# Moving the second layer's modulation blocks into the first layer's MLP, and reordering the projections of a two-layer encoder kernel

## The chip, the cores and the metric

The kernel runs on one core of a Trainium2 chip. The metric is device microseconds of one execution; several executions were timed and their median is quoted. The core's engines are PE (TensorE, matrix products), DVE (VectorE), ACT (ScalarE), POOL (GpSimd) and SP (SyncE, which here only issues DMAs); each runs its own list of instructions in order, and they hand work to each other through semaphores.

## The reference, cut to what matters

Two layers, one batch, 512 tokens of width 1024, all in float32:

```python
c_act = silu(c)
for l in range(2):
    mod = c_act @ w_ada[l] + b_ada[l]                 # 6144 numbers
    sh_a, sc_a, g_a, sh_m, sc_m, g_m = split(mod, 6)
    h = x * (1 + sc_a) + sh_a
    a_q, a_k, a_v, b_cq, b_ckv, b_kr, c_q, c_k, c_v = split(h @ w_in[l])
    y = concat(dilated_mixture(a_q, a_k, a_v), mla(b_cq, b_ckv, b_kr),
               axial_gqa(c_q, c_k, c_v)) @ w_o[l]
    x = layer_norm(ALPHA * x + (1 + g_a) * y)
    h = x * (1 + sc_m) + sh_m
    x = layer_norm(ALPHA * x + (1 + g_m) * (square(relu(h @ w1[l])) @ w2[l]))
```

`axial_gqa` normalises its q and k per head and rotates them (rope). `mla` normalises the compressed b_cq and b_ckv and multiplies them by small matrices `w_uq` and `w_ukv`. The modulation `mod` depends only on `c`, so it can be formed at any time before its use.

## The kernel before, in words

**Products.** Every float32 operand is split into a high part (`_hi`, by ACT) and a low part (`_lo`, the difference, by DVE), and each product is three matmuls (`three`, L1507 to L1509). Weights come as slabs of 128 rows through a ring of eight slots (`slab_raw`, `slab_hi`, `slab_lo`; SP issues them at L370 in the loop over `CHUNKS`): a slot is loaded again when PE has used the slab that lay in it (`slab_free`).

**A layer.** Six chunks of `w_in` are worked through, eight slabs each: C_QA, C_QKV, B_CQ (384 columns), B_CKV (288), A_V (256), A_QK (512). Between B_CKV and A_V stand PE's transposes `tc` (L1639, the four column tiles of C's q, `cst`) and `tk` (L1648, C's k and the normalised `cq`); after A_V stand the transposes `tkv` (L1658, of `ckv` and its rotary part), then the job `ad0`, A_QK, and the three small products `uq`, `uk`, `bv`, then `ad1` and `ad2`, then the attention of 16 heads, the output projection (`w_o`, slabs 48 to 63), and the MLP in eight groups of 512 hidden columns. `rope_tile` (L1045 to L1063, DVE) rotates one of the four token tiles of `cst`; two tiles stand between the splits of B_CKV and two behind them. PSUM has eight banks; `free_after` makes PE wait, before a job, until all that stood before the job ahead of it is evacuated.

**Modulation.** The 6144 numbers of a layer are 12 blocks of 512 columns: 0 and 1 shift, 2 and 3 scale, 4 and 5 gate of the attention, 6 to 11 the same of the MLP. SP loads a block in two halves of 1 MB (`ada_load`, L351) into the two halves of `ada_w`; a half is loaded again only when DVE has used it (`ada_half`). DVE takes eight multiply-adds per block (`ada_piece`, L940, one per 128 rows of `w_ada`), PE sums over the partitions with a matrix of ones (`mod_cols`, L1479, for a column form; L1624 and L1790 for a gate), ACT moves the result. Blocks 0 to 3 of the first layer come in the setup. In each layer, blocks 4 to 9 are formed among the projections (table `ADA_LOADS` for SP, `ada(n, k)` between the splits for DVE; jobs `ad0`, `ad1`, `ad2` on PE), blocks 10 and 11 in the first two steps of the MLP, and in the first layer four more steps of the MLP form blocks 0 to 3 of the next.

**An MLP step** (`mlp_step` on each engine): PE multiplies by `w1` for the next group (96 matmuls), then by the two halves of `w2` for this group (48 each), the summing matmuls ahead of the second half. DVE's order is: low parts of `w1` slots 4 to 7, the block's eight pieces, low parts of `w2` slots 0 to 3, square of the relu in four parts (L1288 to L1290), low parts of `w2` slots 4 to 7, `add_up` (L1315), low parts of the next `w1` slots 0 to 3, `add_up`. In the first steps POOL applies the gain and shift of the norm to `X` (`affine_part`).

Of the kernel before, what the change touches and what calls it, by code (L numbers as in the profile page):

```python
# [28 lines left out]
DEPTH = 2  # L29
P = 128  # L30
# [22 lines left out]
OWN = NBLK - AHEAD  # L53


ADA_LOADS = {7: [0], 8: [1], 13: [2], 17: [3], 24: [4], 26: [5], 38: [6], 42: [7], 47: [8], 49: [9], 52: [10],
# [3 lines left out]
LATE = NBLK - AHEAD - NOW  # L60

JOBS = [("lnp", 8, 0), ("lnq", 8, 0), ("cqa", 4, 0), ("cqkv", 4, 0), ("bcq", 4, 0), ("bckv", 4, 0),
# [3 lines left out]
JOB = {name: i for i, (name, _, _) in enumerate(JOBS)}  # L66

READY = {"lnp": 8, "lnq": 8, "tc": 4, "tk": 4, "tkv": 3, "uq": 4, "uk": 2, "bv": 4, "lnr": 8, "lns": 8}
A_PRE = sum(a for _, a, _ in JOBS)
D_PRE = sum(d for _, _, d in JOBS)  # L70
A_LAYER = A_PRE + 4 * (GROUPS - 1) + LATE + AHEAD
# [29 lines left out]
def block_in_step(l, gm):  # L101

    return NOW + gm if gm < LATE else NBLK - AHEAD + gm - LATE if l < DEPTH - 1 and gm < LATE + AHEAD else None


def a_before(name):
    return sum(a for _, a, _ in JOBS[:JOB[name]])

# [9 lines left out]
def trunk(nc, t_in, out, scratch):  # L118
# [3 lines left out]
    with ExitStack() as ctx:  # L122
# [15 lines left out]
        mod_a = keep("mod_a", [P, 16])  # L138
        mod_m = keep("mod_m", [P, 16])
# [61 lines left out]
        ckv = over("ckv", [P, TT, 288], 0)  # L201
# [35 lines left out]
        SETS = {"lnp": LOW, "lnq": LOW, "wo0": ODD, "wo1": EVEN, "lnr": ODD, "lns": ODD, "w1": EVEN}  # L237

        def banks(job):
            name = JOBS[job][0]  # L240
            return SETS[name] if name in SETS else LOW if job % 2 else HIGH

# [101 lines left out]
        def _(sp):  # L344
# [27 lines left out]
            for l in range(DEPTH):  # L372
                for i in range(PRE):
# [15 lines left out]
                    for n in ADA_LOADS.get(i, ()):  # L389
                        wait_apart(sp, ada_half, l * 2 * NBLK + (2 * AHEAD + n - 1))  # L390
                        ada_load(l, slice(512 * (AHEAD + n // 2), 512 * (AHEAD + n // 2) + 512), n % 2)
                    if i == 55:
# [6 lines left out]
                        wait_apart(sp, ada_half, l * 2 * NBLK + 2 * (AHEAD + NOW))  # L399
# [15 lines left out]
                def w2_slabs(g, at, slot):  # L415
                    for j in range(2):
                        for f in range(4):
                            slab(slot + 4 * j + f, t_in["w2"][l, bass.ds(g * 512 + f * P, P), 512 * j:512 * j + 512],
                                 at + 4 * j + f)
# [3 lines left out]
                def group_slabs(gm, block=None):  # L423
                    w1_slabs(gm + 1, l * SLABS + gm * 16 + (PRE + 8 + 1), 0)
                    if block is not None:
                        lay, at, col = block
                        for half in range(2):
                            wait_apart(sp, ada_half, at + half)
                            ada_load(lay, col, half)
                    w2_slabs(gm, l * SLABS + gm * 16 + (PRE + 16 + 1), 0)  # L430

                for gm in range(LATE):
                    n = AHEAD + NOW + gm
                    group_slabs(gm, (l, l * 2 * NBLK + 2 * n - 1, slice(512 * n, 512 * n + 512)))
                with sp.Fori(0, AHEAD // 2) as it:
                    for u in range(2):
                        b = it * 2 + u
                        group_slabs(it * 2 + (LATE + u), None if l == DEPTH - 1 else
                                    (l + 1, l * 2 * NBLK + b * 2 + (2 * NBLK - 1), bass.ds(b * 512, 512)))
                group_slabs(GROUPS - 2)  # L440
                w2_slabs(GROUPS - 1, l * SLABS + (SLABS - 8 + 1), 0)
# [146 lines left out]
        def _(act):  # L588
# [3 lines left out]
            for b in range(AHEAD):  # L592
                act.wait_ge(mod_ready, b + 1)
                act.activation(mod_a[:, 4 * b:4 * b + 4], bank[b][:, 0:4], ACT.Copy,
                               bias=float(b >= 2)).then_inc(setup_act, 1)
# [7 lines left out]
            for l in range(DEPTH):  # L603
# [59 lines left out]
                def ada_evac(job, n):  # L663

                    for b in range(2):
                        act.wait_ge(mod_ready, l * NBLK + AHEAD + n + b + 1)
                        src = banks(JOB[job])[b]
                        if n == 0:
                            evac(gate[:, 0, 512 * b:512 * b + 512], src[:, :], bias=1.0)
                        else:  # L670
                            c = 4 * (n - 2 + b)
                            evac(mod_m[:, c:c + 4], src[:, 0:4], bias=float(n == 4))


# [24 lines left out]
                act.wait_ge(evac_act, l * A_LAYER + a_before("bcq"))  # L699
# [10 lines left out]
                act.wait_ge(evac_act, l * A_LAYER + a_before("bckv"))  # L710
# [5 lines left out]
                for t in range(TT):  # L716
                    act.wait_ge(brstd_done, l * 8 + t + 1)
                    act.activation(cq[:, t, :], cq[:, t, :], ACT.Copy, scale=rms[:, t, 10:11]).then_inc(cq_scaled, 1)
                for k in range(6):
# [3 lines left out]
                for t in range(TT):  # L723
                    evac(ckv[:, t, :], banks(JOB["bckv"])[t][:, 0:RKV + ROPE])
                for b in range(4):
                    act.wait_ge(bank_ready, l * B_LAYER + ready_before("tc") + b + 1)
                    evac(qC[:, b, :], banks(JOB["tc"])[b][:, :])
# [1191 lines left out]
```

## Time and profile before

| what | value |
|---|---|
| median of 3 runs | 1396.7 us (1396.67 to 1399.14) |
| the profiled execution | 1397.01 us, of which the span of the trace is 1395.3 us |
| granted TensorE clock, mean | 0.986 of full speed |
| PE busy | 1323.5 us, 95% of the span |
| DVE / ACT / POOL busy | 983.5 / 605.6 / 327.0 us |
| share of the chain that ended last | PE 69%, DVE 11%, ACT 6%, DMA 6%, POOL 5% |

Times in the views are microseconds from the start of the span. The first layer's projections begin at 43.6, its attention at 185.56, its MLP steps at about 379; the second layer's projections begin at about 714, its attention at 854.27, its MLP steps at about 1052. An engine's idle time counts only where another engine, in the end PE, waits for it.

### The profile page before, as it was taken

The page shows a single profiled execution, that of the slowest core. Times are in us where ns is not written, and L with a number is a line of the kernel's source. Part 1 is how long each engine was busy: PE and PEld are TensorE (multiplying, and loading weights), DVE is VectorE, ACT ScalarE, POOL GpSimd, SP SyncE. Part 2 cuts the span into 40 slices and gives each one's busy share as a digit, 9 for nine tenths or more (in the row PEclk, how much of TensorE's full clock was granted, in tenths as well). Part 3 has the DMA queues.
Part 4 walks back from the last instruction along what each step waited for, and adds up shares of the span by engine and source line. Part 5 has one row for each costly group of instructions (what it writes and reads, how often), then busy time and mean ns, then how long its engine had stood idle before and what let it go on. Part 6 is the DMA issues. An engine that isn't in the chain of part 4 may idle for free.

```text
span 1395.3 us, 19894 instructions
## 1 busy us (share of the span) xinstructions
PE 1323.5 (95%) x6888; PEld 1117.9 (80%) x6888; DVE 983.5 (70%) x1668; ACT 605.6 (43%) x1260; POOL 327.0 (23%) x427
## 2 busy tenths in 40 slices
PE   4998999999999999999999899899999999999995
PEld 2898778788988888888879787678898888888884
DVE  6668779975688565755775887999377954534577
ACT  0446478971632223222254546798253232222321
POOL 0014046651324000000030403967040700000005
PEclk9999999999999999999999999999999999999998
DMA  8854500003344442443236362000225432233322
GB/s 292 298 202 150 198 27 1 28 8 114 112 137 159 151 157 93 158 156 92 83 112 245 125 223 93 1 28 1 91 81 177 151 98 94 96 98 98 98 96 93
DMA packets 88165, 164.54 MB, mean 118 GB/s; under 512 B 8024, under 2 KB 18648, under 8 KB 88080
## 3 DMA queue, kind: packets, MB, share of 16 engines
q1 hardware_dynamic: 87408, 161.08, 35.0%
q10 hardware_dynamic: 672, 2.36, 0.5%
q8 instruction: 50, 0.82, 0.2%
q14 instruction: 35, 0.29, 0.1%
HBM read 159.21 MB, written 4.19 MB: 117 GB/s over the span
## 4 chain that ended last, share of the span: by engine, by line
PE 69%; DVE 11%; ACT 6%; DMA 6%; POOL 5%; issue 3%; SPq 0%; POOLq 0%; ACTq 0%; DVEq 0%
PE bank L1507 21%; PE bank L1508 21%; PE bank L1509 21%; DMA slab_raw<-in_w_in 3%; PE bank L1725 2%; DVE pt_lo L1180 1%; DMA ada_w<-in_w_ada 1%; POOL prob L538 1%; DVE ada_sum L940 1%; DVE smax L1167 1%; PE bank L1538 1%; PE bank L1479 1%; ACT slab_hi L608 1%; ACT pt_hi L824 1%; DVE stats L1220 1%
## 5 line engine op out<-in xcount | busy, mean ns | idle before, releaser
L1507 PE MATMUL bank<-hT_hi,slab_hi 128*128 128x512 f32 (+1 forms) x640 | 236.0, 369 | 2.4 <-ACT kB L757 2.4
L1509 PE MATMUL bank<-hT_hi,slab_lo 128*128 128x512 f32 (+1 forms) x640 | 235.4, 368 | 0.0
L1508 PE MATMUL bank<-hT_lo,slab_hi 128*128 128x512 f32 (+1 forms) x640 | 235.4, 368 | 0.0
L1282 DVE TENSOR_TENSOR slab_lo<-slab_raw,slab_hi 128x512 fp32r<-128x512 f32 x240 | 172.2, 769 | 66.4 <-ACT slab_hi L882 44.2
L1507 PE MATMUL bank<-slab_hi,h_hi 128*128 128x512 f32 x512 | 201.5, 394 | 0.2 <-DVE slab_lo L1282 0.2
L1509 PE MATMUL bank<-slab_hi,h_lo 128*128 128x512 f32 x512 | 199.3, 389 | 0.0
L1508 PE MATMUL bank<-slab_lo,h_hi 128*128 128x512 f32 x512 | 199.3, 389 | 0.0
L1507 PE MATMUL bank<-slab_hi,hT_hi 128*128 128x384 f32 (+3 forms) x448 | 153.7, 343 | 8.5 <-DVE slab_lo L984 4.7
L500 POOL TENSOR_SCALAR mv<-mv 128x1 f32<-128x1 f32 x16 | 5.5, 346 | 639.0 <-DVE mv L1228 638.3
L984 DVE TENSOR_TENSOR slab_lo<-slab_raw,slab_hi 128x512 fp32r<-128x512 f32 (+3 forms) x144 | 83.3, 586 | 101.7 <-ACT slab_hi L608 101.4
L1508 PE MATMUL bank<-slab_lo,hT_hi 128*128 128x384 f32 (+3 forms) x448 | 151.5, 338 | 0.0
L1509 PE MATMUL bank<-slab_hi,hT_lo 128*128 128x384 f32 (+3 forms) x448 | 151.4, 338 | 0.0
L1507 PEld LDWEIGHTS bank<-hT_hi,slab_hi 128*128 128x128 f32 x640 | 120.6, 188 | 23.9 <-ACT kB L757 4.1
L1509 PEld LDWEIGHTS bank<-hT_hi,slab_lo 128*128 128x128 f32 x640 | 120.6, 188 | 20.1
L1508 PEld LDWEIGHTS bank<-hT_lo,slab_hi 128*128 128x128 f32 x640 | 120.7, 189 | 19.9
L940 DVE SCALAR_TENSOR_TENSOR ada_sum<-ada_w,c_col,ada_sum 128x512 f32<-128x512 f32 x168 | 127.7, 760 | 11.6 <-DMA ada_w<-in_w_ada 7.6
L608 ACT ACTIVATE slab_hi<-slab_raw 128x512 fp32r<-128x512 f32 (+3 forms) x144 | 74.2, 547 | 128.1 <-DMA slab_raw<-in_w_o 68.7
L1507 PEld LDWEIGHTS bank<-slab_hi,h_hi 128*128 128x128 f32 x512 | 96.1, 188 | 21.4 <-issue 1.9
L1508 PEld LDWEIGHTS bank<-slab_lo,h_hi 128*128 128x128 f32 x512 | 96.1, 188 | 20.7 <-issue 1.0
L1509 PEld LDWEIGHTS bank<-slab_hi,h_lo 128*128 128x128 f32 x512 | 96.1, 188 | 20.1
L1315 DVE TENSOR_TENSOR acc<-bank,acc 128x512 f32<-128x512 f32 x96 | 59.6, 682 | 72.8 <-PE bank L1509 72.8
L537 POOL TENSOR_TENSOR smax<-smax,mone 128x1 f32<-128x1 f32 x112 | 66.1, 590 | 148.3 <-ACT prob L815 148.1
(199 smaller groups left out, 2558.1 us busy)
## 6 DMA issues: line engine op xcount, KB each, us to landing
slab_raw<-in_w SPq DMA_DIRECT2D x256, 256.0 KB, 2.7
ada_w<-in_w_ada SPq DMA_DIRECT2D x48, 1024.0 KB, 5.9
slab_raw<-in_w_in SPq DMA_DIRECT2D x48, 192.0 KB, 5.3
slab_raw<-in_w_o SPq DMA_DIRECT2D x32, 256.0 KB, 2.7
slab_raw<-in_w_in SPq DMA_DIRECT2D x16, 256.0 KB, 3.4
band<-bias_rows SPq DMA_DIRECT2D x8, 448.0 KB, 3.2
slab_raw<-in_w_in SPq DMA_DIRECT2D x16, 144.0 KB, 4.7
X<-in_x SPq DMA_DIRECT2D x1, 2048.0 KB, 9.6
```

The lines of the kernel that those rows point to most:

```text
L537: after(step(pool.tensor_tensor(smax[:, u % 4, 2:3], smax[:, u % 4, 1:2], mone[:, 0:1], ALU.pow)))
L538: pool.tensor_scalar(p, p, smax[:, u % 4, 2:3], 1.0, ALU.mult, ALU.mult).then_inc(normed, 1)
L608: act.activation(slab_hi[:, slot, 0:width], slab_raw[:, slot, 0:width], ACT.Copy).then_inc(slab_hi_done, 1)
L824: act.activation(pt_hi[:, half % 2, :, (u % 2) * P:(u % 2) * P + P], t_bank(u)[:, :].rearrange("p (k q) -> p k q", k=TT), ACT.Copy).then_i ...
L940: return dve.scalar_tensor_tensor(out=dst, in0=ada_w[:, k // 4, k % 4, :], scalar=c_col[:, 1, k:k + 1], in1=ada_b[:, :] if k == 0 else dst ...
L984: dve.tensor_tensor(slab_lo[:, slot, 0:width], slab_raw[:, slot, 0:width], f32(slab_hi[:, slot, 0:width]), ALU.subtract).then_inc(slab_lo_ ...
L1282: dve.tensor_tensor(slab_lo[:, slot, :], slab_raw[:, slot, :], f32(slab_hi[:, slot, :]), ALU.subtract).then_inc(slab_lo_done, 1)
L1315: dve.tensor_tensor(dst, set_[t][:, :], dst, ALU.add).then_inc(evac_dve, 1)
L1507: pe.matmul(dst, a_hi, w_hi, start=first, stop=False)
L1508: pe.matmul(dst, a_hi, w_lo, start=False, stop=False)
L1509: return pe.matmul(dst, a_lo, w_hi, start=False, stop=last)
L1725: ins = pe.transpose(t_bank(u)[:, k * P:(k + 1) * P], prob[:, u % 4, k * P:(k + 1) * P], ident[:, :])
```

## The change

1. The second layer's blocks 4 to 11 are no longer formed in the second layer's projections: in the first layer's MLP, each of the first six steps now forms two blocks in place of one. Step 0 forms the layer's own gates 10 and 11; step 1 the next layer's gates 4 and 5; steps 2 to 5 its blocks 0 and 1, 2 and 3, 6 and 7, 8 and 9. In the second layer only step 0 forms blocks (10 and 11).
2. In the first layer, blocks 4 to 9 stay among the projections, but the loads of blocks 7 to 9 move from slabs 38 to 55 to slabs 50 to 55 of the list. `ad0` becomes `gates_job` ahead of `tc`, `ad1` and `ad2` become `mods_job`, with no wait for evacuations between its four blocks.
3. A_V moves ahead of `tc`, and `tkv` behind A_QK. Two of the four `rope_tile` calls move among A_V's splits. DVE takes two of `tc`'s four evacuations. The rotary part of `ckv` gets a tile of its own.
4. `tk`, A_QK, `tkv`, `uq`, `bv` wait bank by bank (`bank_free`) in place of `free_after`.

```diff
-ADA_LOADS = {7: [0], 8: [1], 13: [2], 17: [3], 24: [4], 26: [5], 38: [6], 42: [7], 47: [8], 49: [9], 52: [10],
+ADA_LOADS = {7: [0], 8: [1], 13: [2], 17: [3], 24: [4], 26: [5], 50: [6], 51: [7], 52: [8], 53: [9], 54: [10],
              55: [11]}
-                    for n in ADA_LOADS.get(i, ()):
-                        wait_apart(sp, ada_half, l * 2 * NBLK + (2 * AHEAD + n - 1))
+                    for n in ADA_LOADS.get(i, ()) if l == 0 else ():
+                        sp.wait_ge(ada_half, 2 * AHEAD + n - 1)
...
+                    for half in range(2):
+                        wait_apart(sp, ada_half, at * 2 + (half - 1))
+                        ada_load(lay, cols[0], half)
+                    for half in range(2):
+                        w2_slabs(gm, base, (2 * half, 2 * half + 1))
+                        wait_apart(sp, ada_half, at * 2 + (half + 1))
+                        ada_load(lay, cols[1], half)
+                    w2_slabs(gm, base, range(4, 8))
...
+                for k in range(5, 8):
                     split(40 + k, 512)
+                for k in range(6):
+                    split(48 + k, 512)
+                slab_job_done(A_QK)
+                for b in range(4):
+                    evac(qkA[:, b, :], banks(JOB["aqk"])[b][:, :], scale=SC_A if b < 2 else 1.0)
...
                 for k in range(8):
                     split(32 + k, 256)
-                    ada(2, k)
+                    if k in (3, 6):
+                        rope_tile(k // 3 + 1)
...
+                def split_and_ada(k):
+                    split(48 + k, 512)
+                    if l == 0:
+                        for n in range(3 * k, 3 * k + 3):
+                            ada(3 + n // 8, n % 8)
+                if l == 0:
+                    for k in range(8):
+                        ada(2, k)
                 for k in range(4):
+                    split_and_ada(k)
...
                     for k in range(4, 8):
                         split_at(k, base_at + (PRE + 8 + k + 1))
                     if block is not None:
-                        ada_next(block)
+                        ada_next(block, 0)
                     for k in range(4):
                         split_at(k, base_at + (PRE + 16 + k + 1))
+                    if block is not None:
+                        ada_next(block, 1)
                     for f in range(4):
                         square_relu(1 - u, f, relu_at + f + 1)
...
+                def bank_free(job, b):
+                    prev = CHAIN[CHAIN.index(job) - 2]
+                    if b < len(EVICTS[prev]):
+                        nth = EVICTS[prev][:b + 1].count(EVICTS[prev][b])
+                        if EVICTS[prev][b] == "A":
+                            pe.wait_ge(evac_act, a_at(l, prev) + nth)
+                        else:
+                            pe.wait_ge(evac_dve, l * D_LAYER + d_before(prev) + nth)
...
                 chunk_job("bckv", B_CKV, 288)
+                chunk_job("av", A_V, 256)
                 free_after("tc")
-                for b in range(4):
+                if l == 0:
+                    gates_job()
+                for b in (2, 3, 0, 1):
...
                     if mod is not None:
-                        pe.wait_ge(ada_half, mod * 2 + 2)
-                        if wide:
...
+                        for v in range(2):
+                            pe.wait_ge(ada_half, mod * 2 + (2 * v + 2))
+                            if wide:
+                                pe.matmul(h1_set[3 - v][:, :], ones[:, :], ada_sum[:, v, :], start=True, stop=True
+                                          ).then_inc(mod_ready, 1)
+                            else:
+                                mod_cols(h1_set[3], ada_sum[:, v, :], 4 * v)
```

How the order moves on three engines. First PE in the second layer, around the end of B_CKV (288 columns wide; A_V is the one of 256, A_QK the one of 512). Before:

```order
L1508 MATMUL bank<-slab_lo,hT_hi 128x288
L1509 MATMUL bank<-slab_hi,hT_lo 128x288
L1639 MATMUL bank<-ident,cst 128x128 x16
L1648 MATMUL bank<-ident,cst 128x128 x4
L1648 MATMUL bank<-ident,cq 128x128 x12
L1507 MATMUL bank<-slab_hi,hT_hi 128x256
```

And now:

```order
L1559 MATMUL bank<-slab_lo,hT_hi 128x256
L1560 MATMUL bank<-slab_hi,hT_lo 128x256
L1697 MATMUL bank<-ident,cst 128x128 x16
L1706 MATMUL bank<-ident,cst 128x128 x4
L1706 MATMUL bank<-ident,cq 128x128 x12
L1558 MATMUL bank<-hT_hi,slab_hi 128x512
```

The transposes of `cst` stood right behind B_CKV; now the whole of A_V stands between, and A_QK follows them.

Second, SP in the first layer, from the last slabs of A_QK to the end of the first half of `w_o` (`ada_w` rows are the 1 MB halves). Before:

```order
L370 DMA slab_raw<-in_w_in 128x512 x3
L351 DMA ada_w<-in_w_ada 128x4x512
L370 DMA slab_raw<-in_w_in 128x512 x5
L351 DMA ada_w<-in_w_ada 128x4x512
L353 DMA ada_b<-in_b_ada 1x512
L370 DMA slab_raw<-in_w_o 128x512 x2
L351 DMA ada_w<-in_w_ada 128x4x512
L370 DMA slab_raw<-in_w_o 128x512 x3
L351 DMA ada_w<-in_w_ada 128x4x512
```

And now:

```order
L377 DMA slab_raw<-in_w_in 128x512 x8
L377 DMA slab_raw<-in_w_o 128x512 x3
L358 DMA ada_w<-in_w_ada 128x4x512
L360 DMA ada_b<-in_b_ada 1x512
L377 DMA slab_raw<-in_w_o 128x512
L358 DMA ada_w<-in_w_ada 128x4x512
L377 DMA slab_raw<-in_w_o 128x512
L358 DMA ada_w<-in_w_ada 128x4x512
L360 DMA ada_b<-in_b_ada 1x512
L377 DMA slab_raw<-in_w_o 128x512
L358 DMA ada_w<-in_w_ada 128x4x512
```

The six last halves, spread over the slabs 38 to 55, now alternate with single `w_o` slabs, so that each of these slabs stands behind a load that waits for DVE.

Third, DVE in step 0 of the first layer's MLP (`slab_lo` are the low parts of slabs, `sqr`, `h_hi` and `h_lo` the squared relu). Before:

```order
L1282 TENSOR_TENSOR slab_lo<-slab_raw,slab_hi 128x512 x4
L940 SCALAR_TENSOR_TENSOR ada_sum<-ada_w,c_col,ada_b 128x512
L940 SCALAR_TENSOR_TENSOR ada_sum<-ada_w,c_col,ada_sum 128x512 x7
L1282 TENSOR_TENSOR slab_lo<-slab_raw,slab_hi 128x512 x4
L1288 TENSOR_TENSOR sqr<-relu 128x512
```

And now:

```order
L1325 TENSOR_TENSOR slab_lo<-slab_raw,slab_hi 128x512 x4
L968 SCALAR_TENSOR_TENSOR ada_sum<-ada_w,c_col,ada_b 128x512
L968 SCALAR_TENSOR_TENSOR ada_sum<-ada_w,c_col,ada_sum 128x512 x7
L1325 TENSOR_TENSOR slab_lo<-slab_raw,slab_hi 128x512 x4
L968 SCALAR_TENSOR_TENSOR ada_sum<-ada_w,c_col,ada_b 128x512
L968 SCALAR_TENSOR_TENSOR ada_sum<-ada_w,c_col,ada_sum 128x512 x7
L1331 TENSOR_TENSOR sqr<-relu 128x512
```

A second block's eight pieces stand between the low parts of the `w2` slabs and the squares.

## Rows read from the trace of the kernel before

**Rows 1.** The page: its head, and PE's share of the span.

```profile
span 1395.3 us, 19894 instructions
PE 1323.5 (95%) x6888; PEld 1117.9 (80%) x6888; DVE 983.5 (70%) x1668; ACT 605.6 (43%) x1260; POOL 327.0 (23%) x427
```

**Rows 2.** Groups by line, PE, 714 to 855; columns: busy, mean ns, idle before and releasers.

```profile
L1507 PE MATMUL bank<-slab_hi,hT_hi 128*128 128x384 f32 (+2 forms) x160 | 51.7, 323 | 5.7 <-DVE slab_lo L984 2.3 <-issue 1.7 <-DVE hT_lo L994 1.3
...
L1639 PE MATMUL bank<-ident,cst 128*128 128x128 f32 x16 | 3.7, 398 | 4.7 <-DVE cst L1063 4.7
```

**Rows 3.** Timeline, PE, second layer: start, duration, instruction, [idle before and releaser].

```profile
786.17 0.38 PE L1639 MATMUL bank<-ident,cst 128*128 128x128 f32 x2
...
797.34 0.36 PE L1507 MATMUL bank<-slab_hi,hT_hi 128*128 128x256 f32 x1
...
808.94 1.47 PE L1658 MATMUL bank<-ident,ckv 128*128 128x128 f32 x12
810.40 1.98 PE L1624 MATMUL bank<-ada_sum,ones 128*128 128x512 f32 x4
813.60 0.50 PE L1507 MATMUL bank<-hT_hi,slab_hi 128*128 128x512 f32 x1 [1.21 <-ACT kB L757]
...
849.27 4.74 PE L1479 MATMUL bank<-ones,ada_sum 128*128 128x1 f32 x32
854.27 0.79 PE L1712 MATMUL bank<-k_hi,q_hi 128*128 128x512 f32 x1 [0.26 <-ACT mod_m L612]
```

**Rows 4.** Windows: engines' busy time, then granted PE clock, DMA share, GB/s.

```profile
791.00:796.00 5.00, 4.38 (x21) 4.38 (x22) 5.00 (x11) 2.85 (x5) 0.00 (x0) 0.50 0.00 2
```

**Rows 5.** Timeline, DVE, second layer, the last work ahead of the first scores.

```profile
852.51 0.68 DVE L1148 TENSOR_TENSOR q_hi<-qC,q_hi 64x512 fp32r<-64x512 f32 x1
```

**Rows 6.** One tile's view: `ada_w`, 132 to 168; then `slab_raw`, 515 to 520.

```profile
DMA to landing us min/median/max: 5.2/5.8/6.7
...
DMA to landing us min/median/max: 6.9/8.0/9.1
```

**Rows 7.** Timeline, first layer: DVE, then PE at the first score.

```profile
172.54 1.54 DVE L940 SCALAR_TENSOR_TENSOR ada_sum<-ada_w,c_col,ada_sum 128x512 f32<-128x512 f32 x2 [2.84 <-DMA ada_w<-in_w_ada]
...
185.56 0.79 PE L1712 MATMUL bank<-k_hi,q_hi 128*128 128x512 f32 x1 [0.26 <-ACT mod_m L612]
```

**Rows 8.** Timeline, PE, first layer's MLP: the summing matmuls and the next ones.

```profile
411.65 1.02 PE L1790 MATMUL bank<-ada_sum,ones 128*128 128x512 f32 x2
...
412.74 0.40 PE L1508 MATMUL bank<-slab_lo,h_hi 128*128 128x512 f32 x1
412.97 0.40 PE L1509 MATMUL bank<-slab_hi,h_lo 128*128 128x512 f32 x1
...
500.50 0.95 PE L1479 MATMUL bank<-ones,ada_sum 128*128 128x1 f32 x8
...
501.63 0.40 PE L1508 MATMUL bank<-slab_lo,h_hi 128*128 128x512 f32 x1
```

**Rows 9.** Timeline, DVE, first layer's MLP, steps 0, 1 and 3.

```profile
390.17 5.54 DVE L940 SCALAR_TENSOR_TENSOR ada_sum<-ada_w,c_col,ada_sum 128x512 f32<-128x512 f32 x7
395.63 2.49 DVE L1282 TENSOR_TENSOR slab_lo<-slab_raw,slab_hi 128x512 fp32r<-128x512 f32 x4
401.59 0.69 DVE L1288 TENSOR_TENSOR sqr<-relu 128x512 f32<-128x512 f32 x1 [3.48 <-ACT relu L886]
...
408.76 5.77 DVE L1282 TENSOR_TENSOR slab_lo<-slab_raw,slab_hi 128x512 fp32r<-128x512 f32 x4
...
446.02 0.69 DVE L1288 TENSOR_TENSOR sqr<-relu 128x512 f32<-128x512 f32 x1 [3.38 <-ACT relu L886]
...
535.00 0.69 DVE L1288 TENSOR_TENSOR sqr<-relu 128x512 f32<-128x512 f32 x1 [5.50 <-ACT relu L886]
```

**Rows 10.** Timeline, POOL, first layer's MLP: first and last of its 16 operations on `X`.

```profile
409.28 3.00 POOL L489 TENSOR_TENSOR X<-X,lnrow 128x512 f32<-128x512 f32 x2 [38.06 <-DVE h_lo L1290]
...
431.57 3.32 POOL L492 TENSOR_TENSOR X<-X,lnrow 128x512 f32<-128x512 f32 x2
```

More of the change, by code:

```diff
@@ L98, with a_at, relus_at @@
           for m, h in HEADS]
[L101 to L107, printed above, removed]
+def a_at(l, name):
+    return l * A_FIRST + sum(a for n, a, _ in JOBS[:JOB[name]] if l == 0 or n not in FIRST_LAYER_ONLY)
+def relus_at(l, gm):
+    mods = min(gm, 2) * WIDE + max(gm - 2, 0) if l == 0 else min(gm, 1) * WIDE
+    return a_at(l, "w1") + 4 + 4 * gm + mods
 def d_before(name):
@@ L413, in w1_slabs, with w2_slabs @@
                         slab(slot + k, t_in["w1"][l, k * P:(k + 1) * P, bass.ds(g * 512, 512)], at + k)
[L415 to L419, printed above, removed]
+                def w2_slabs(g, at, slots):
+                    for slot in slots:
+                        slab(slot, t_in["w2"][l, bass.ds(g * 512 + slot % 4 * P, P),
+                                              512 * (slot // 4):512 * (slot // 4) + 512], at + slot)
@@ L421, in _, with group_slabs @@
                 w1_slabs(0, l * SLABS + PRE + 1, 0)
-                def group_slabs(gm, block=None):
+                def group_slabs(gm, lay=None, at=None, cols=None):
+                    base = l * SLABS + gm * 16 + (PRE + 16 + 1)
                     w1_slabs(gm + 1, l * SLABS + gm * 16 + (PRE + 8 + 1), 0)
[L425 to L430, printed above, removed]
@@ L1093, in _ @@
                 dve.tensor_tensor(kr, t1, t2, ALU.add).then_inc(kr_roped, 1)
+                for k in range(2):
+                    split(40 + k, 512)
+                for b in range(2, 4):
+                    dve.wait_ge(bank_ready, l * B_LAYER + ready_before("tc") + b - 1)
+                    dve.tensor_copy(qC[:, b, :], banks(JOB["tc"])[b][:, :]).then_inc(evac_dve, 1)
+                for k in range(2, 5):
+                    split(40 + k, 512)
                 for b in range(3):
@@ L1127, in _ @@
                 step(ins)
+                for k in range(6, 8):
+                    split_and_ada(k)
                 def v_src(i):
@@ L1649, in _ @@
                     ins.then_inc(bank_ready, 1)
-                chunk_job("av", A_V, 256)
-                free_after("tkv")
+                for k in range(8):
+                    slab_ready(l * SLABS + 8 * A_QK + k + 1)
+                    for c in range(4):
+                        if k == 0:
+                            bank_free("aqk", c)
+                        ins = three(banks(JOB["aqk"])[c][:, :], slab_hi[:, k, c * P:(c + 1) * P],
+                                    slab_lo[:, k, c * P:(c + 1) * P], hT_hi[:, k, :], hT_lo[:, k, :], k == 0, k == 7)
+                    ins.then_inc(slab_free, 1)
                 pe.wait_ge(kr_roped, l + 1)
                 for b in range(3):
+                    bank_free("tkv", b)
                     for t in range(TT):
```

348 lines of the change are left out of this document (172 added, 176 removed), and 4 rows, old and new, of the table JOBS.

## The prediction

> **What bounds the kernel now.** I read the page first: PE is busy for 1323.5 of 1395.3 us [rows 1], so only some 72 us can be won without taking matmuls away, and every other engine counts only where PE waits for it. The groups by line, cut to the second layer's projections, name the waits: 4.7 us ahead of the transposes of `cst` (for DVE's rope) and 2.3 us for low parts of slabs that DVE had not made [rows 2]. The timeline shows what lies around them: from the end of B_CKV (786.17) to the first A_V matmul (797.34) 11.17 us pass for 32 transposes [rows 3], of which those after the wait run at a granted clock of 0.50, the 1.2 GHz level [rows 4]. The first layer shows the same pattern, not listed. The MLP steps have no PE wait of over 0.2 us; there DVE has spare time instead, 3.4 to 5.5 us a step while it waits for the relu [rows 9]. So the change takes DVE and SP work from a stage where PE waits and puts it where PE does not. What decides is whether the spare time there holds it.
>
> **Second layer's projections: what is removed.** 48 pieces of about 0.77 us (1.54 for two [rows 7]) leave DVE here, and twelve loads of 1 MB leave SP's queue; no slab stands behind a load that waits for DVE any more.
> - Transposes: two rope tiles now run beside A_V, which keeps PE busy for 11.6 us (797.34 to 808.94 before). With no wait ahead I expect no fall of the clock; at full clock twelve transposes take 1.47 us (0.122 each), so 32 take 3.9: 11.17 - 3.9 = 7.3 us won [rows 3]. If the clock falls all the same, 3.9 less.
> - `ad0` and the wait for `kB` behind it, 810.40 to 813.60, go: 3.2 us [rows 3].
> - `ad1` and `ad2` go, but between 849.27 and the first score at 854.27 DVE must still prepare k and q, which ends at 852.51 + 0.68 = 853.19 [rows 5]: only 1.1 us of the 5.0 are won. What is late next is that preparation.
> - The waits for low parts: 2.3 us [rows 2].
>
> Sum -13.9 us; bounds -10.0 (clock falls) and -15.5 (1.3 us of waits for `hT_lo` [rows 2] and 0.3 for ACT go too).
>
> **First layer's projections.** PE could win the same on the transposes, but before the attention it needs blocks 4 to 9, which DVE still makes here. In the old trace the last pieces start at 172.54, after 2.84 us of waiting for their load, and the first score comes at 185.56 [rows 7]. In the new order SP issues half 6 only behind the third `w_o` slab and once DVE has used block 6's first half; by the old durations A_QK starts at about 134.4, DVE finishes `u_lo` at about 143 and those four pieces at 146. From there the halves go one by one: a load lands 5.2 to 6.7 us after issue, median 5.8 [rows 6]; then four pieces and a split or two take 3.8; then the next load into that half may start. Half 6 lands at 151.8 and is used by 155.6, half 8 lands at 161.4 and is used by 165.2. Then DVE has 12 pieces (9.1), 4 splits (2.6), `ckvT_lo` (1.4) and the rotary part of `uq` (4.1): 182.4; then k and q (2.1): 184.5. On the way slab 53 stands behind half 8 in SP's queue, ACT's evacuation of A_QK behind that slab, and `uq` waits some 3 us, all inside the same time. I take the first score at 185.1, -0.5 us; bounds -4 (no load waited for) and +2.5 (6.7 us each). So the reordering gains nearly nothing here: a wait for rope becomes a wait for the last block.
>
> **First layer's MLP: what is added.**
> - Six more blocks are summed on PE. A gate delays the next matmuls by 412.74 - 411.65 - 0.23 = 0.86 us, a column block by 501.63 - 500.50 - 0.23 = 0.90 [rows 8]. Nothing hides it: 6 x 0.88 = +5.3 us.
> - Step 0. DVE's first block ends at 395.63 as before [rows 9]. SP holds `w2` slots 2 and 3 behind the second block's first half, which it may issue once four pieces are done, at 392.5; the half lands after 5.8, the slabs about 0.8 later each, and DVE has their low parts at about 401.1. Eight pieces (6.24, by 5.54 for seven) end at 407.3; the squares (401.59 to 408.76, 7.17) at 414.5 instead of 408.76. The low part of slot 4 follows, at 1.44 us where POOL works on `X` (four took 5.77 there, 2.49 elsewhere [rows 9]). It is there at about 415.5; PE wants it when both gates are through, at 411.65 + 1.72 = 413.4. Stall +2.1 us.
> - Step 1. DVE comes out of step 0 some 5 us late, and POOL's 25.6 us (409.28 to 434.89 [rows 10]) begin as much later, so the first pieces meet it again. The same walk: pieces to 445.1, low parts of slots 2 and 3 at 450.5, second pieces to 456.7, squares to 463.9, slot 4 at 464.6, where PE asks at 460.9. Stall +3.7 us. Both together +5.8, bounds +1.5 (slots 2 and 3 land at once) and +8.
> - Steps 2 to 5. Without POOL the slack of 5.5 us [rows 9] must take 6.24 and about 3 of waiting for slots 2 and 3; slot 4 is then ready 33.5 to 34.9 us into the step, and PE asks for it at 34.5. I take +1.0 for the four; bounds 0 and +6.
>
> **Second layer's MLP.** Step 0 has the second gate and the chain of step 0 above: +2.1 us (bounds +0.5, +2.5). The gate itself only comes from step 1, which is shorter by as much.
>
> **Sum.** -13.9 - 0.5 + 5.3 + 5.8 + 1.0 + 2.1 = -0.2 us against the profiled execution (1397.01), so 1396.8; the median lies 0.3 below it: **1396.5**. All low ends together give -12, all high ends +14.
>
> **A rule against the trace.** How soon a 1 MB half lands decides five of these terms. The rows show 5.2 to 6.7 us for single halves, and up to 9.1 for a slab behind two of them [rows 6]. The Trainium skill ("DMA: Bandwidth & Descriptors", section "Anatomy of one DMA — SWDGE (gpsimd) path") gives a fixed part of about 2 us plus the bytes at 436 GB/s, for another issuing engine; that would be an estimated 4.4 us, and the trace does not agree. By the page's figure each of the stalls would be about 1.4 us shorter and the sum near -7 us.
>
> **Rivals.**
> - *DVE and SP keep up* (faster): halves alone land at the low end, 5.2, the slabs behind them are ready sooner, or PE finds slot 4 in time by other slack. Then steps 0 and 1 stall about 1 us each, steps 2 to 5 and the second layer's step 0 not at all, and -13.9 - 1.5 + 5.3 + 2 = -8.1: 1388.6 us. For it: the old steps show no wait on PE at all. Against it: the walk through DVE's order is mostly its own busy time. The page's rule above works in this direction. Chance 0.33.
> - *Every step falls behind* (slower): the second block's halves share the queue with the first block's second half and four slabs, and land as late as the slabs behind two halves do (up to 9.1 us [rows 6]). It decides as soon as the second half lands more than about 2 us after 22 us into the step, because slot 4 has only about a microsecond to spare. Then steps 2 to 5 stall 2.5 us each: +9, 1405.5 us. For it: SP's queue is in order, and DVE's chain is nearly as long as the step. Against it: at the median landing of 5.8 us the walk still leaves slot 4 in time, or nearly so. Chance 0.20.
> - *The first layer gains as the second does*: the loads come earlier than I walked, and PE starts the attention at about 178: another -7, 1389.5 us. Against it: the 12 pieces and splits behind half 8 are DVE's own time. Chance 0.07.
> - The forecast has 0.40, and a range of its own of 1392 to 1401.
>
> **How the numbers follow.** About 0.2% (2.8 us) is what a measurement of this kernel can tell from no change. The forecast lies inside that band with 0.6 of its 0.40, and to either side with 0.2 each; the first and third rivals are faster, but for a tenth, the second slower. So faster 0.42, same 0.30, slower 0.28. The range 1388.5 to 1405.5 reaches to both large rivals and leaves out the rest of their tails.
>
> **What would show it.** Right: in the second layer no wait of the `cst` transposes and a clock of 1.00 there, from the end of A_V to A_QK about 4 us, and about 12 us less from the end of B_CKV to the first score; in the first layer a first score within 2 us of 185.6, with DVE waiting for `ada_w` ahead of it and PE idle ahead of the summing matmuls; PE waits for `slab_lo` of the second `w2` half in steps 0 and 1; steps 2 to 5 longer by 0.9 to 1.2 us each. Wrong: a first score in the first layer below 181, or steps 0 and 1 without a wait, or steps 2 to 5 longer by over 2 us.

## The result, and the profile after

The changed kernel takes 1389.3 us (median of 4 runs, 1388.6 to 1390.0) where the one before takes 1396.8 (1396.7 to 1399.1): a ratio of 0.9939 with a 95% interval of 0.9927 to 0.9952, so 7.5 us less. The forecast was 1396.5; the measured time lies next to the first rival's (1388.6), though not by that rival's terms, as the part on the prediction shows. The profiled execution took 1388.87 us, 8.1 less than the profiled one of before, with a mean granted clock of 0.988 (0.986). Its page, which answers to [rows 1]:

```profile
span 1387.1 us, 19960 instructions
PE 1317.0 (95%) x6888; PEld 1113.3 (80%) x6888; DVE 992.6 (72%) x1673; ACT 602.3 (43%) x1258; POOL 329.2 (24%) x427
```

The two spans cut into stages, at PE's rows for the first scores of each layer (185.56 and 854.27 before, 181.21 and 844.20 now), the transposes of `X` behind each attention (348.62, 1021.26; 344.27, 1012.07) and the second layer's first matmul with `w_in` (715.14; 721.09):

| stage | before | now | measured | forecast |
|---|---|---|---|---|
| to the first layer's first score | 185.56 | 181.21 | -4.35 | -0.5 |
| first layer's attention and `w_o` | 163.06 | 163.06 | 0 | 0 |
| first layer's MLP | 366.52 | 376.82 | +10.30 | +12.1 |
| second layer's projections | 139.13 | 123.11 | -16.02 | -13.9 |
| second layer's attention and `w_o` | 166.99 | 167.87 | +0.88 | 0 |
| second layer's MLP, to the end | 374.04 | 375.03 | +0.99 | +2.1 |
| sum | 1395.3 | 1387.1 | -8.20 | -0.2 |

The stretch that lost blocks is the second layer's projections: six of them (4 to 9) and no others stood there before. Second layer, timeline of PE from the first transposes of `cst` to the first score, now (before: [rows 3]), and the window of those transposes (before: [rows 4]):

```profile
799.74 1.91 PE L1697 MATMUL bank<-ident,cst 128*128 128x128 f32 x16
801.48 0.60 PE L1706 MATMUL bank<-ident,cst 128*128 128x128 f32 x4
801.92 1.47 PE L1706 MATMUL bank<-ident,cq 128*128 128x128 f32 x12
803.15 0.47 PE L1558 MATMUL bank<-hT_hi,slab_hi 128*128 128x512 f32 x1
...
844.20 0.77 PE L1773 MATMUL bank<-k_hi,q_hi 128*128 128x512 f32 x1 [3.90 <-DVE q_hi L1191]
```

```profile
799.70:803.10 3.40, 3.40 (x33) 3.40 (x32) 1.98 (x3) 3.06 (x8) 0.00 (x0) 1.00 0.52 151
```

No wait, a clock of 1.00, and 803.15 - 799.74 = 3.41 us for what took 11.17. What is late next is the preparation of k and q, as forecast: 3.90 us.

First layer, timeline of PE, now (before: [rows 7]): the wait ahead of `uq` for ACT's evacuation of A_QK, the last summing matmuls, the first score.

```profile
159.49 0.47 PE L1558 MATMUL bank<-cqT_hi,u_hi 128*128 128x512 f32 x1 [4.25 <-ACT qkA L632]
...
179.01 1.87 PE L1521 MATMUL bank<-ones,ada_sum 128*128 128x1 f32 x8 [1.24 <-DVE ada_sum L968]
181.21 0.79 PE L1773 MATMUL bank<-k_hi,q_hi 128*128 128x512 f32 x1 [0.34 <-ACT mods L632]
```

DVE's timeline beside it (first piece behind `u_lo`, the two waits for loads, the last pieces), SP's issue of half 6 (SPq is SP's DMA queue), and the landings of the `ada_w` halves from 132 to 182 (before: [rows 6]):

```profile
140.55 0.75 DVE L968 SCALAR_TENSOR_TENSOR ada_sum<-ada_w,c_col,ada_b 128x512 f32<-128x512 f32 x1
...
148.83 0.75 DVE L968 SCALAR_TENSOR_TENSOR ada_sum<-ada_w,c_col,ada_b 128x512 f32<-128x512 f32 x1 [1.35 <-DMA ada_b<-in_b_ada]
...
157.66 0.75 DVE L968 SCALAR_TENSOR_TENSOR ada_sum<-ada_w,c_col,ada_b 128x512 f32<-128x512 f32 x1 [1.54 <-DMA ada_b<-in_b_ada]
...
176.63 2.32 DVE L968 SCALAR_TENSOR_TENSOR ada_sum<-ada_w,c_col,ada_sum 128x512 f32<-128x512 f32 x3
```

```profile
143.69 0.38 SPq L358 DMA_DIRECT2D ada_w<-in_w_ada  x1
```

```profile
DMA to landing us min/median/max: 4.9/5.0/5.2
```

First layer's MLP, timeline of PE, now (before: [rows 8]): the summing matmuls of steps 0 to 3 and the two stalls behind them.

```profile
407.38 1.88 PE L1852 MATMUL bank<-ada_sum,ones 128*128 128x512 f32 x4
410.00 0.47 PE L1558 MATMUL bank<-slab_hi,h_hi 128*128 128x512 f32 x1 [0.75 <-DVE slab_lo L1325]
...
455.49 1.98 PE L1852 MATMUL bank<-ada_sum,ones 128*128 128x512 f32 x4 [1.69 <-ACT relu L914]
459.13 0.47 PE L1558 MATMUL bank<-slab_hi,h_hi 128*128 128x512 f32 x1 [1.66 <-ACT slab_hi L922]
...
502.74 1.84 PE L1521 MATMUL bank<-ones,ada_sum 128*128 128x1 f32 x16
...
548.11 1.84 PE L1521 MATMUL bank<-ones,ada_sum 128*128 128x1 f32 x16
```

Step 0 stalls 0.75 us, step 1 1.69 + 1.66 = 3.35 us. Steps 2 to 5 have no wait; each takes 548.11 - 502.74 = 45.37 us, 0.90 more than before (44.47). DVE in steps 0 and 1 (before: [rows 9]):

```profile
409.17 5.79 DVE L1325 TENSOR_TENSOR slab_lo<-slab_raw,slab_hi 128x512 fp32r<-128x512 f32 x4
414.89 2.47 DVE L1358 TENSOR_TENSOR acc<-bank,acc 128x512 f32<-128x512 f32 x4
...
432.89 7.36 DVE L968 SCALAR_TENSOR_TENSOR ada_sum<-ada_w,c_col,ada_sum 128x512 f32<-128x512 f32 x7
443.66 1.32 DVE L1325 TENSOR_TENSOR slab_lo<-slab_raw,slab_hi 128x512 fp32r<-128x512 f32 x2 [2.21 <-ACT slab_hi L910]
445.68 5.54 DVE L968 SCALAR_TENSOR_TENSOR ada_sum<-ada_w,c_col,ada_sum 128x512 f32<-128x512 f32 x7
...
458.30 2.49 DVE L1325 TENSOR_TENSOR slab_lo<-slab_raw,slab_hi 128x512 fp32r<-128x512 f32 x4
460.71 2.48 DVE L1358 TENSOR_TENSOR acc<-bank,acc 128x512 f32<-128x512 f32 x4
```

While POOL works on `X` (409.7 to 435.7 now), four low parts take 5.79 instead of 2.49 us; the additions from PSUM take 2.47 either way. Step 1's pieces begin beside POOL and end behind it: the seven of the row above take 7.36 instead of 5.54. The Trainium skill ("SBUF — State Buffer", section "SBUF: two separate sides") says that VectorE and GpSimd share one pair of ports, which a VectorE operation with two SBUF inputs locks against a GpSimd operation that reads SBUF, and the other way round. The trace agrees: the low parts have both inputs in SBUF and are slowed, the additions have one in PSUM and are not.

### The profile page after: what moved, and what is told of

Read it like the earlier page. It is cut to its first block, busy times and chain, and to the rows that moved or that the text cites. A ratio compares the mean times of both kernels' runs of the same rounds, so it can differ in the third digit from the quotient of the medians.

```text
span 1387.1 us, 19960 instructions
## 1 busy us (share of the span) xinstructions
PE 1317.0 (95%) x6888; PEld 1113.3 (80%) x6888; DVE 992.6 (72%) x1673; ACT 602.3 (43%) x1258; POOL 329.2 (24%) x427
## 4 chain that ended last, share of the span: by engine, by line
PE 64%; DVE 17%; DMA 6%; ACT 5%; POOL 4%; issue 3%; SPq 1%; POOLq 0%; ACTq 0%; DVEq 0%
PE bank L1558 20%; PE bank L1559 20%; PE bank L1560 20%; DVE ada_sum L968 4%; PE bank L1786 2%; DMA slab_raw<-in_w_in 2%; DVE pt_lo L1223 1%; DVE smax L1210 1%; DMA slab_raw<-in_w 1%; PE bank L1589 1%; DVE slab_lo L1325 1%; DVE h_lo L1333 1%; DVE sqr L1331 1%; POOL prob L558 1%; ACT pt_hi L851 1%
## 5 line engine op out<-in xcount | busy, mean ns | idle before, releaser
L1325 DVE TENSOR_TENSOR slab_lo<-slab_raw,slab_hi 128x512 fp32r<-128x512 f32 x240 | 176.2, 781 | 82.4 <-ACT slab_hi L910 60.1
```

The source lines that it names most:

```text
L1325: dve.tensor_tensor(slab_lo[:, slot, :], slab_raw[:, slot, :], f32(slab_hi[:, slot, :]), ALU.subtract).then_inc(slab_lo_done, 1)
```

## The experiments

All medians stand against runs of the kernel before on the same chip: 1396.85 us for the first four, 1397.0 for the others; the changed kernel's median is 1389.3. The edits are cut to what matters; lines that only keep counts in step are left out.

**Half of the second block left out.** In each MLP step:

```
-for k in range(KT):
+for k in range(KT) if v == 0 else (0, 3, 4, 7):
```

> Leaves out four of the eight pieces of the second block of each MLP step (the sums are then incomplete); loads, summing matmuls and evacuations stay. Theory (the stalls of step 0 and 1 are DVE's own time for the second block, PE's price is the summing matmuls): DVE is 3.1 us earlier behind each second block, so the stalls of 0.75 us in step 0, of 1.69 and 1.66 us in step 1 and of 0.97 us in the second layer's step 0 fall to nothing or to 0.3; steps 2 to 5 stay at 45.37 us each; total about -4.8: 1384.5. Rival (the stalls come from SP's queue, the second half of the w2 slots that lands behind a half block): stalls unchanged within 0.5 us, total 1389. Second rival (steps 2 to 5 are longer because of DVE, not because of the matmuls): these fall by 0.9 each, total 1381.

Measured: 1383.0 us, ratio 0.9894 (0.9867 to 0.992). The first layer's MLP takes 372.33 us instead of 376.82, the second layer's from `X` to the end 1.1 less. The gates of step 1 follow those of step 0 (408.91) after 45.37 us, without a wait, where the changed kernel needs 455.49 - 407.38 = 48.11:

```profile
454.28 1.88 PE L1852 MATMUL bank<-ada_sum,ones 128*128 128x512 f32 x4
```

So the stalls are DVE's own time for the second block, and steps 2 to 5 keep their 45.37 us: there PE pays for the summing matmuls, not for a wait.

**Step 1's two blocks moved to step 6.** SP, DVE, ACT and PE each lose the blocks in step 1 and get them in step 6; in step 6 DVE's work on `acc` and `X` (`base_tile`, one token tile of a loop that stood ahead of the squares) moves behind them:

```
-mlp_step(1, 1, BUSY, relus_at(l, 1), NEXT_AT if l < DEPTH - 1 else None)
+mlp_step(1, 1, BUSY, relus_at(l, 1))
...
+ada_next(NEXT_AT + 8, 0)
 for k in range(4):
     split_at(k, base_at + (PRE + 16 + k + 1))
+ada_next(NEXT_AT + 8, 1)
-for t in range(TT):
-    base_tile(t)
 for f in range(4):
     square_relu(1, f, relu_at + f + 1)
 for k in range(4, 8):
     split_at(k, base_at + (PRE + 16 + k + 1))
+for t in range(2):
+    base_tile(t)
...
```

> First layer's MLP: the two blocks of step 1 are formed in step 6, which had none; there the scaling of acc by the gate and its addition to X stand behind the squares instead of ahead of them, to make room. Theory (step 1 stalls because DVE has a second block there while POOL slows its pieces down to 9.1 us for eight): step 1 gets shorter by the two gates, 1.8 us, and by its stalls of 1.69 and 1.66 us; step 6 gets longer by 1.8 us and by 0 to 1.4 us of new waits; total -2 to -3.3: 1386.5. Rival 1 (POOL and the low parts alone make DVE late in step 1): over 2 us of waits stay there, total 1388 to 1390. Rival 2 (step 6 has no room either): a stall of over 2 us in step 6 or in the last group, total 1388 to 1392.

Measured: 1384.8 us, ratio 0.9903 (0.988 to 0.9926). The MLP takes 372.55 us, 4.3 less. Step 1 has no wait, nor has step 6, where even a stall of 0.28 us is gone:

```profile
680.36 1.88 PE L1865 MATMUL bank<-ada_sum,ones 128*128 128x512 f32 x4
```

POOL's work alone does not stall step 1, and two blocks alone do not stall steps 2 to 6. So step 1's stalls need its blocks; that they need POOL's work as well fits the slower rows above, but no run moves that work alone. Step 0 keeps its stall (0.91 here).

**Transposes ahead of A_V again.** The heart of it, in PE's order (with ACT's and DVE's evacuations to fit):

```
 chunk_job("bckv", B_CKV, 288)
-chunk_job("av", A_V, 256)
 free_after("tc")
...
+chunk_job("av", A_V, 256)
 for k in range(8):
     slab_ready(l * SLABS + 8 * A_QK + k + 1)
```

> Undoes one part of the change: the transposes of the grouped heads' q and k stand behind B_CKV again, ahead of A_V, in both layers (evacuations and low parts in the same order; waits by bank and the moved blocks stay). Theory (A_V hides DVE's rope): in the second layer PE waits for rope again, the transposes run in part at a granted clock of 0.50, and the 32 transposes take about 11 us instead of 3.4, so the way from the layer's start to its first score grows from 123.1 to about 131; in the first layer the last A_QK slabs come about 5.5 us later to DVE, its blocks start so much later, and the first score moves from 181.2 to about 186.5. Total about +13: 1402. Rival 1 (the two blocks taken out were what made DVE late): rope is in time without A_V, the second layer's transposes keep a clock of 1.00 and take under 6 us, first score within 2.5 us of 123.1, total 1389 to 1394. Rival 2 (the end of the first layer's projections is set by its loads alone): first layer unchanged within 1 us, total about 1397.

Measured: 1410.2 us, ratio 1.008 (1.0055 to 1.0105). The second layer's way to its first score takes 133.54 us instead of 123.11. Timeline of PE there, and the window of the last transposes:

```profile
801.38 0.33 PE L1685 MATMUL bank<-ident,cst 128*128 128x128 f32 x1 [0.69 <-DVE cst L1090]
808.17 3.03 PE L1685 MATMUL bank<-ident,cst 128*128 128x128 f32 x13 [6.46 <-DVE cst L1090]
```

```profile
809.00:814.00 5.00, 5.00 (x26) 5.00 (x25) 1.78 (x4) 2.68 (x5) 0.00 (x0) 0.50 0.00 0
```

So with this order of DVE's it is A_V that hides rope, though no block burdens DVE here any more, and with the wait the clock of 0.50 (the 1.2 GHz level) is back. The total is 8 us above the expected 1402. In the second layer the loss is 2.5 us more than I expected, because DVE's last two rope tiles still stand among A_V's low parts, later than before the change: the transposes take 814.20 - 800.31 = 13.9 us, not 11. DVE, from B_CKV's last low part (the first of the five in the row) to the end of the last tile:

```profile
795.99 1.79 DVE L1009 TENSOR_TENSOR slab_lo<-slab_raw,slab_hi 128x288 fp32r<-128x288 f32 x5
...
807.29 0.83 DVE L1090 TENSOR_TENSOR cst<-rt,rms 128x640 f32<-128x640 f32 x1
```

Two tiles of 3.6 us each right behind that low part, as before the change, would have ended near 803.6 instead of 808.1 (an estimate from these rows), and the transposes would still take over 9 us. So the blocks' leaving would not have removed the wait by itself; no run has that order.

In the first layer the first score comes at 192.96, 6.5 us later than I expected and 9 to 10 us later than in the runs with the new order, counted from the start of B_CKV; part of that, too, is DVE's order. It is also 7.4 us later than before the change, which had the transposes in the same place; what differs are the six late halves and DVE's order, not tried apart here. So what PE's order alone is worth in the first layer is not shown.

**The first layer's third block and its loads earlier.** The block's eight pieces move to here from behind the low parts of `u`:

```
-ADA_LOADS = {..., 50: [6], 51: [7], 52: [8], 53: [9], 54: [10], 55: [11]}
+ADA_LOADS = {..., 47: [6], 48: [7], 50: [8], 51: [9], 52: [10], 54: [11]}
...
 for k in range(2):
     split(40 + k, 512)
+for k in range(4):
+    ada(2, k)
...
 for k in range(2, 5):
     split(40 + k, 512)
+for k in range(4, 8):
+    ada(2, k)
```

> First layer's projections: the eight pieces of its third block stand beside the transposes (four ahead of the copies of the transposed q, four behind the fifth low part of A_QK) instead of behind the low parts of u, and the six loads behind it are issued one to three slabs earlier. Nothing else moves. Theory (the first layer's end is set by the row of loads into two halves and by DVE's pieces): DVE fills its 3.15 us wait for the transposes and has no more waits for loads (1.35 and 1.54 us); the wait of 4.25 us ahead of the uq matmuls goes with the earlier slab 53, and the first score comes at 177 (176 to 178.5) instead of 181.2; total about -4: 1385. Rival 1 (PE's own row of matmuls sets it): first score within 1 us of 181.2, total 1389. Rival 2 (the copies behind four pieces hold up A_QK): A_QK starts up to 3 us later and the first score comes at 181 to 184, total 1389 to 1392.

Measured: 1394.6 us, ratio 0.9977 (0.9966 to 0.9988): slower than the changed kernel by 5 us, more than any of the three expected. PE's wait ahead of `uq` doubled, and DVE waited behind it; SP's queue shows why:

```profile
165.50 0.77 PE L1561 MATMUL bank<-cqT_hi,u_hi 128*128 128x512 f32 x1 [9.08 <-ACT qkA L632]
```

```profile
158.52 0.38 SPq L358 DMA_DIRECT2D ada_w<-in_w_ada  x1
158.94 0.37 SPq L360 DMA_DIRECT2D ada_b<-in_b_ada  x1
159.35 0.80 SPq L377 DMA_DIRECT2D slab_raw<-in_w_o  x2
```

The fifth of the halves, which waits for DVE, now stood ahead of slab 53 in SP's queue (158.52, then the slab); ACT splits slab 53 ahead of its evacuation of A_QK; PE and then DVE (8.94 us for `ckvT_hi`) wait for that. The first score came at 188.03.

**The same, with the last four halves behind slab 53.**

```
-50: [8], 51: [9], 52: [10], 54: [11]
+53: [8, 9], 54: [10], 55: [11]
```

> As e3_block6_early, but the four last halves stand behind slabs 53, 53, 54 and 55 in SP's queue, so that no slab that ACT must split ahead of its evacuation of A_QK (up to 53) waits for a load that waits for DVE. Theory (in the first layer the bound is the row half block, load, next half block; in e3 it was covered by slab 53 that stood behind the load of the fifth of these halves): the uq matmuls start at 156 to 158 instead of 159.5 (165.5 in e3), the load of half 8 lands at about 154 instead of 157.7, and the first score comes 23.6 us behind it, at 178 (177 to 179.5) where three other runs with the old order have 181.2 to 182.9; total about -4.5: 1385. Rival (PE's own row): first score within 1 us of 182, total 1389.

Measured: 1385.4 us, ratio 0.9926 (0.9909 to 0.9942). No wait ahead of `uq`, which starts at 155.80; half 8 is used from 155.25 on, 2.4 us earlier (3.4 counted from the start of B_CKV), and the first score comes 22.8 us behind that:

```profile
175.87 1.87 PE L1524 MATMUL bank<-ones,ada_sum 128*128 128x1 f32 x8 [3.07 <-DVE ada_sum L968]
178.07 0.79 PE L1776 MATMUL bank<-k_hi,q_hi 128*128 128x512 f32 x1 [0.34 <-ACT mods L632]
```

**A_QK evacuated ahead of slabs 50 to 53.** ACT:

```
-for k in range(6):
+for k in range(2):
     split(48 + k, 512)
 slab_job_done(A_QK)
...
+for k in range(2, 6):
+    split(48 + k, 512)
```

> The changed kernel with one order turned round: ACT evacuates A_QK, ckvT and kB ahead of the low parts' high halves of slabs 50 to 53 instead of behind them, so that PE does not wait for slab 53. Theory (the wait of 4.25 us ahead of the uq matmuls is covered: DVE's last pieces end at 178.9 whatever PE does): that wait falls below 1 us, the wait ahead of the last summing matmuls grows from 1.2 to 4 or 5 us, the first layer's first score stays at 181 to 183, total 1389 +- 1.5. Rival (PE's row ends last in the first layer): first score 3 us earlier, total 1386.

Measured: 1394.1 us, ratio 0.998 (0.997 to 0.999). PE's wait ahead of `uq` is gone (156.47), and still the first score comes 4 to 5 us later, counted from the start of B_CKV; the theory had no change there. DVE, then PE:

```profile
161.40 0.69 DVE L1014 TENSOR_TENSOR slab_lo<-slab_raw,slab_hi 128x512 fp32r<-128x512 f32 x1 [5.78 <-ACT slab_hi L628]
```

```profile
185.30 1.86 PE L1523 MATMUL bank<-ones,ada_sum 128*128 128x1 f32 x8 [5.00 <-DVE ada_sum L970]
187.50 0.79 PE L1775 MATMUL bank<-k_hi,q_hi 128*128 128x512 f32 x1 [0.34 <-ACT mods L632]
```

What I had overlooked is that DVE needs slab 50's high half before its next pieces. 5.78 us put into DVE's row came out as 4 to 5 us at the first score, 4 us taken off PE's row came out as nothing: PE then waits 5.00 us for DVE's last pieces. DVE's row is the bound there.

**The second layer's first k and q early.** ACT, and DVE likewise in the second layer; `ckvT_hi` moves to the place of `cq`:

```
+act.wait_ge(bank_ready, l * B_LAYER + ready_before("uq") + 4)
+prepare_k(0)
+prepare_q(0)
 for k in range(6, 8):
     split(48 + k, 512)
...
-act.wait_ge(evac_act, a_at(l, "adm"))
-prepare_k(0)
-prepare_q(0)
```

> Second layer: k and q of the first head are split by ACT and DVE right behind the uq matmuls instead of behind all evacuations (ckvT_hi moves to the place of the finished cq, so that they have room); the first layer's DVE order stays. Theory (the last 3.9 us ahead of the second layer's first score are the two engines' row behind the last evacuation, what my sum took as the next thing that is late): the wait falls to about 0.8, the way from the layer's start to the first score from 123.1 to 120; total about -3 to -4: 1385.8. Rival (the last evacuations of the compressed heads end as late, and PE waits for them): the wait stays over 2.5 us, total 1388 to 1389.

Measured: 1386.6 us, ratio 0.9926 (0.991 to 0.9943). The second layer's way to its first score takes 120.36 us, and the wait is another's:

```profile
842.49 0.50 PE L1777 MATMUL bank<-k_hi,q_hi 128*128 128x512 f32 x1 [1.16 <-ACT vB L632]
```

**Three of these together**: step 1's blocks in step 6, the third block with its late halves behind slab 53, and the first k and q early, with one more edit, not run alone, the low parts between the squares:

```
 for f in range(4):
     square_relu(1 - u, f, relu_at + f + 1)
-for k in range(4, 8):
-    split_at(k, base_at + (PRE + 16 + k + 1))
+    if f >= 2:
+        for k in (2 * f, 2 * f + 1):
+            split_at(k, base_at + (PRE + 16 + k + 1))
```

> All that the theories hold to be worth something, together: the blocks of step 1 in step 6 (as e4_step6), k and q of the second layer's first head early (as e5_prep_early), the first layer's third block and loads earlier (as e7_block6_loads_behind_53), and in every MLP step the low parts of slots 4 to 7 of w2 between the squares (two behind the third, two behind the fourth) instead of behind them all. Theory (four different waits of PE, each with nothing behind it): the stalls of 0.75 and 0.97 us in the two layers' step 0 go, -1.7; with -4.6 of the step's move, -3.5 and -4.5 that makes about -14: 1375 (1373 to 1379). Rival (the gains cover one another, or the clock falls in the same places): 1380 to 1384.

Measured: 1376.3 us (1375.3 to 1376.9), ratio 0.9853 (0.9837 to 0.987). It beats both kernels: 20.7 us below the one before, 13 below the changed one. First score at 177.34, MLP 371.59 us, second layer's projections 120.31, its last stage 373.9, no stall in any step 0. The gains of the three, measured alone (4.5, 3.9 and 2.7), make 11.1; with about 2 us for the stalls of the two layers' step 0 they add up, so none of these waits covered another.

## Why the prediction was wrong

The forecast was no change (-0.2 us on the profiled execution), and 8 us were won there: nearly every term erred towards slower. The time is the first rival's, in which DVE and SP keep up, but that is in part luck: that rival had 2 us of stalls in the first layer's MLP and none in the second's, where 4.1 and 0.97 were measured, and larger gains in both layers' projections than it held made up for them. Point by point:

- **First layer's projections, -0.5 forecast, -4.35 measured: the step that failed most.** The step is "half 6 lands at 151.8 and half 8 lands at 161.4". Half 6 was issued at 143.69, not 146, and used from 148.83; half 8 from 157.66. The rest of that walk holds: I had 185.1 - 161.4 = 23.7 us from half 8 to the first score, the trace has 181.21 - 157.66 = 23.55. Of the 3.7 us by which half 8 came sooner, 1.2 are two loads that were used 5.1 and 5.2 us after issue instead of 5.8 (I took the median of a stretch in which the halves shared the queue with many slabs [rows 6]), 1.2 are DVE's walk up to and between them, and 1.3 are in the spread of the start and not put down to the change: ten profiles of programs whose order of work is the same up to there start B_CKV between 101.69 and 103.49 us, the one before at 103.04, the changed one at 101.76. From the start of B_CKV on, the new order is 2.0 to 3.1 us faster in four profiles. That the first layer's wait becomes one for the last block was right (1.24 us ahead of the summing matmuls), and the experiments show it from both sides: half 8 used 3.4 us earlier, counted from the start of B_CKV, with no later wait for a load, gave some 4 us, DVE held up for 5.78 cost 4 to 5.
- **The landing.** The rows give 4.9 to 5.2 us for halves with little else in the queue, against the 5.8 that I took. The estimate of 4.4 us that I set against the trace, from the Trainium skill, was by 436 GB/s; the same page of the Trainium skill ("DMA: Bandwidth & Descriptors", section "Where 436 GB/s comes from") says that for HBM to SBUF a limit near 358 GB/s binds. With the 2 us that the section "Anatomy of one DMA — SWDGE (gpsimd) path" there gives as the fixed part, that makes an estimated 4.9 us, and the trace agrees.
- **Second layer's projections, -13.9 forecast, -16.02 measured.** From the end of B_CKV to the first score 12.1 us are won (788.23 to 844.20 against 786.17 to 854.27), where the terms make 11.6. Ahead of it 3.9 are won, not 2.3. The step that failed here is the price of a wait: I took the idle time that the profile lists. The waits for low parts went as forecast (2.3 listed), and 0.3 for ACT, but set matmul by matmul against the changed kernel, the old row falls back by more at each: 1.4 us where 1.17 is listed, 0.6 at 0.33, 0.9 at 0.64, 0.7 at 0.48, and 0.3 at two other places without a listed wait. Together that is the 3.9. The first of them, before and now:

```profile
748.64 0.34 PE L1509 MATMUL bank<-slab_hi,hT_lo 128*128 128x384 f32 x1
750.15 0.41 PE L1507 MATMUL bank<-slab_hi,hT_hi 128*128 128x384 f32 x1 [1.17 <-DVE slab_lo L984]
...
754.62 0.33 PE L1560 MATMUL bank<-slab_hi,hT_lo 128*128 128x384 f32 x1
754.79 0.33 PE L1558 MATMUL bank<-slab_hi,hT_hi 128*128 128x384 f32 x1
```

Without the wait the next matmul starts 0.17 us behind the one ahead, with it 1.51: 1.34 us are lost, not 1.17, because matmuls in a row overlap and the idle time is counted from the end of the one ahead. Five other runs have the same 123.1 us, so they are no accident. That the clock stays at 1.00 without the wait was right, and so was the next late thing, but not its size: I left 3.9 us there as if they had to be, and 2.75 of them could be had by another order.

- **Six more blocks on PE, +5.3 forecast.** Right: 4 x 0.90 in steps 2 to 5, 0.86 in step 0 (1.88 for 1.02), about as much in step 1. This part is the price that the experiments could not take away.
- **Stalls of steps 0 and 1, +5.8 forecast, 0.75 + 3.35 = 4.1 measured.** Step 0 was mis-sized: its slots 2 and 3 were ready about a microsecond sooner than walked. Step 1's 3.7 was nearly right, but half of it came at a place that I had not named: the squares end late, so the last relu leaves its bank late, and the gates' own matmuls wait (1.69) ahead of slot 4 (1.66). The row lost a little more than the list says: from step 0's gates to step 3's sums pass 548.11 - 407.38 = 140.73 us, 4.6 more than three steps of 45.37.
- **Steps 2 to 5, +1.0 forecast, no stall.** The walk had slot 4 between 1 us early and 0.4 late; it is in time.
- **Second layer's step 0, +2.1 forecast, +0.99 measured**, a stall of 0.97 from the same chain as step 0's.
- **Second layer's attention, 0 forecast, +0.88.** Four other programs with the same order there have 166.9 to 167.0 us, as before the change (166.99): see below.

So the walks were sound in their order, but the loads in them were taken with a landing time from a more crowded stretch than the one they moved into, and a wait that goes was priced at its listed idle time.

## What to carry to other kernels

When a change moves loads, take their landing time from rows in which as little else is in the queue as in the new place; five terms here rested on one median. A wait on the busiest engine is worth removing only if the row that ends last passes through it: taking 4 us off PE ahead of `uq` gave nothing, while most of the microseconds put on DVE came through. Where the row that ends last does pass through a wait, removing it can be worth more than the idle time that the profile lists: here four waits each cost PE's row about 0.25 us more. And an in-order queue links engines that share no data: a load that waits for DVE holds the slab behind it, that slab holds ACT, and ACT's next evacuation holds PE.

## What the runs showed of the hardware

After the same wait of 3.90 us ahead of the second layer's first score, the granted clock of 0.50 (1.2 GHz) lasted for different times in programs that are alike there. The changed kernel, then the one with step 6 (windows; the last three columns are granted clock, DMA share, GB/s):

```profile
844.20:850.00 5.80, 5.09 (x13) 3.31 (x14) 3.27 (x5) 3.16 (x8) 2.70 (x4) 0.50 0.00 0
850.00:853.00 3.00, 3.00 (x12) 2.40 (x12) 1.99 (x4) 2.52 (x8) 2.80 (x5) 0.50 0.00 0
```

```profile
841.60:844.40 2.80, 2.80 (x6) 1.78 (x6) 1.38 (x2) 0.78 (x2) 0.00 (x0) 0.50 0.00 0
844.40:847.40 3.00, 1.80 (x9) 0.99 (x8) 1.89 (x3) 2.40 (x8) 2.71 (x4) 0.98 0.00 0
```

The stage from there to the transposes of `X` takes 167.87 us in the first and 167.00 in the second. Of the other profiles with that wait, two show the long stretch at 0.50 (167.88, 168.04) and three the short one (166.94 to 166.96). With the wait cut to 1.16 us the clock stayed at 1.00 and the stage took 166.63; in the combined kernel, with 1.15, it fell to a mean of 0.66 three microseconds later all the same (167.43). So some 0.9 us of that stage differ between programs that have the same work there. Each was profiled once, so whether one program differs as much from execution to execution is not shown; but a profile with these 0.9 us says nothing of an edit elsewhere.
